# Log decays kept whole and summed over tokens by plain float32 products on TensorE

### Which function is being tuned?

```python
log_alpha = jax.nn.log_sigmoid((za @ w_alpha + b_alpha).astype(jnp.float32)) / B_GATE_NORM
# gla_chunk_causal, chunks of 64 tokens, 4 heads, key dim 64
cum = jnp.cumsum(la, axis=2)
total = cum[:, :, -1]
k_dec = kc * jnp.exp(total[:, :, None] - cum)
kv = jnp.einsum('bcshk,bcshv->bchkv', k_dec, vc)
decay = jnp.exp(total)
def step(state, inp):
    d, u = inp
    state = d[..., None] * state + u
    return state, state
```

### What was edited?

The log decays `la` get two buffers and go to TensorE as they are, in float32. The high copy on ScalarE and the low subtraction on VectorE are gone. The products of the sums are taken once for each pair and matrix instead of twice, in plain float32, with the constant matrices in plain float32. The first product from pair 3 on (`all_r` with `earlier`) stays float32r. The wait for the low part becomes a wait for `la`, and from pair 2 on VectorE waits for the sums two pairs earlier before it overwrites a buffer. The start of the next region in SBUF is set by hand so that its place is kept; two mask copies fewer are made on VectorE.

```diff
@@ def decay_sums(p):
-                hi, lo = la_of(p)
-                pe.wait_ge(la_lo_ready, p + 1)
+                pe.wait_ge(la_ready, p + 1)
...
-                parts = (hi, lo)
                 if p >= SUMMED_FROM:
...
                 elif p:
-                    for part in la_of(p - 1):
-                        mm(c_acc[:], upto_r[:], part, start=False, stop=False, skip_group_check=True)
-                        mm(c_acc[:, 0:256], all_r[:], part[:, 1], start=False, stop=False, skip_group_check=True)
-                for part in parts:
-                    mm(c_acc[:], later_r[:], part, start=p == 0 and part is hi, stop=False, skip_group_check=True)
-                    last = mm(c_acc[:, 256:512], all_r[:], part[:, 0], start=False, stop=part is lo, skip_group_check=True)
+                    before = la_of(p - 1)
+                    mm(c_acc[:], upto, before, start=False, stop=False, skip_group_check=True)
+                    mm(c_acc[:, 0:256], every[:], before[:, 1], start=False, stop=False, skip_group_check=True)
+                these = la_of(p)
+                mm(c_acc[:], later, these, start=p == 0, stop=False, skip_group_check=True)
+                last = mm(c_acc[:, 256:512], every[:], these[:, 0], start=False, stop=True, skip_group_check=True)
                 last.then_inc(c_full, 1)
@@ def own_chunk_sums():
-                pe.wait_ge(la_lo_ready, PAIRS)
-                for part in (la_own_hi, la_own_lo):
-                    mm(ps_t[1][:], suffix_r[:], part[:], start=part is la_own_hi, stop=part is la_own_lo)
+                pe.wait_ge(la_ready, PAIRS)
+                mm(ps_t[1][:], suffix, la_own[:], start=True, stop=True)
@@ def log_decay(p, meanwhile=lambda: None):
-                dst = la_own if own(p) else la
+                dst = la_of(p)
                 dve.wait_ge(log_ready, p + 1)
-                if p:
-                    dve.wait_ge(la_lo_ready, p)
+                if p >= 2:
+                    dve.wait_ge(c_full, p)
...
                 meanwhile()
-                dve.wait_ge(la_hi_ready, p + 1)
-                hi, lo = la_of(p)
-                V.tensor_tensor(lo[:] if own(p) else lo, dst[:], (hi[:] if own(p) else hi).bitcast(F32), ALU.subtract).then_inc(la_lo_ready, 1)
@@ block.scalar
-            def log_decay_high(p):
-                act.wait_ge(la_ready, p + 1)
-                hi, _ = la_of(p)
-                if p >= 2 and not own(p):
-                    act.wait_ge(c_full, p)
-                A(hi[:] if own(p) else hi, la_own[:] if own(p) else la[:], ACT.Copy).then_inc(la_hi_ready, 1)
```

More of the change, by code:

```diff
@@ L186, in build @@
     wkz_raw = place("wkz_raw", [P, KB, KZ], at=early_at)
-    la = place("la", [P, 2, 256])
-    la_hi = place("la_hi", [P, 2, 2, 256], F32R)
-    la_lo = place("la_lo", [P, 2, 2, 256], F32R)
+    la = place("la", [P, 2, 2, 256])
     kd_odd = place("kd_odd", [P, 2, 256])
+    cursor[0] = early_at + 12 * D
     put = packer(early_at, cursor[0])
@@ L211, in build @@
     earlier = place("earlier", [LOW_RANK_AT[1] + 1, 256], F32R)
-    la_own_hi = place("la_own_hi", [P, 2, 256], F32R)
-    la_own_lo = place("la_own_lo", [P, 2, 256], F32R)
     ksum = place("ksum", [P, 256])
@@ L221, in build @@
     tables = place("tables", [P, sum(TABLES.values())])
-    later_r = place("later_r", [P, P], F32R)
-    upto_r = place("upto_r", [P, P], F32R)
+    every = place("every", [P, P])
     all_r = place("all_r", [P, P], F32R)
-    suffix_r = place("suffix_r", [P, P], F32R)
     ones = place("ones", [P, P])
@@ L274, in build @@
         h_scaled h_hi_ready h_ready
-        acc_full kz_ready w_al_cleared w_al_hi_ready w_al_ready zaT_full zaT_hi_ready zaT_ready z_full log_ready la_ready la_hi_ready la_lo_ready
+        acc_full kz_ready w_al_cleared w_al_hi_ready w_al_ready zaT_full zaT_hi_ready zaT_ready z_full log_ready la_ready
         c_full c_read earlier_ready kd_ready g_done g_read ksum_ready ksum_full ksum_row_ready
@@ L288, in build @@
      h_scaled, h_hi_ready, h_ready,
-     acc_full, kz_ready, w_al_cleared, w_al_hi_ready, w_al_ready, zaT_full, zaT_hi_ready, zaT_ready, z_full, log_ready, la_ready, la_hi_ready, la_lo_ready,
+     acc_full, kz_ready, w_al_cleared, w_al_hi_ready, w_al_ready, zaT_full, zaT_hi_ready, zaT_ready, z_full, log_ready, la_ready,
      c_full, c_read, earlier_ready, kd_ready, g_done, g_read, ksum_ready, ksum_full, ksum_row_ready,
@@ L348, in la_of @@
     def la_of(p):
-        return (la_own_hi, la_own_lo) if own(p) else (la_hi[:, p % 2], la_lo[:, p % 2])
+        return la_own[:] if own(p) else la[:, p % 2]
     def kz_of(s):
@@ L1083, in _ @@
             V.tensor_tensor(w_al[low, :], w_al_raw[low, :], w_al_hi[low, :].bitcast(F32), ALU.subtract).then_inc(w_al_ready, 1)
-            V.tensor_copy(later_r[:], later)
-            V.tensor_copy(upto_r[:], upto)
-            V.tensor_copy(suffix_r[:], suffix)
+            V.tensor_scalar(every[:], ones[:], 1.0 / 16.0, None, ALU.mult)
             V.tensor_scalar(sink8, sink8, SINK_SCALE, None, ALU.mult)
@@ L1105, in log_decay @@
             def log_decay(p, meanwhile=lambda: None):
-                dst = la_own if own(p) else la
+                dst = la_of(p)
                 dve.wait_ge(log_ready, p + 1)
-                if p:
-                    dve.wait_ge(la_lo_ready, p)
-                V.scalar_tensor_tensor(dst[:].rearrange("p i n -> p (i n)"), logits(p)[:], 0.0, lscr[:].rearrange("p i n -> p (i n)"),
+                if p >= 2:
+                    dve.wait_ge(c_full, p)
+                V.scalar_tensor_tensor(dst.rearrange("p i n -> p (i n)"), logits(p)[:], 0.0, lscr[:].rearrange("p i n -> p (i n)"),
                                        ALU.min, ALU.subtract).then_inc(la_ready, 1)
                 meanwhile()
-                dve.wait_ge(la_hi_ready, p + 1)
-                hi, lo = la_of(p)
-                V.tensor_tensor(lo[:] if own(p) else lo, dst[:], (hi[:] if own(p) else hi).bitcast(F32), ALU.subtract).then_inc(la_lo_ready, 1)
             def weighted_keys(p):
@@ L1129, in sum_so_far @@
                 dve.wait_ge(c_full, p + 1)
-                link(V.scalar_tensor_tensor(earlier_sum[:], c_acc[0:1, 256:512], 16.0, la[0:1, 1, :], ALU.mult, ALU.add))
+                link(V.scalar_tensor_tensor(earlier_sum[:], c_acc[0:1, 256:512], 16.0, la_of(p)[0:1, 1, :], ALU.mult, ALU.add))
                 link(V.tensor_copy(earlier[0:1, :], earlier_sum[:]))
@@ L1600, in _ @@
             cols_high(7)
-            log_decay_high(0)
             log_terms(1)
-            log_decay_high(1)
             weights(0)
@@ L1614, in _ @@
             log_terms(2)
-            log_decay_high(2)
             cols_high(9)
@@ L1629, in _ @@
                 log_terms(p - 1)
-                log_decay_high(p - 1)
                 if 2 * p + 3 < BLOCKS:
```

### What did one profiled run look like?

How to read it: one execution, slowest core, us unless ns; L and a number is a source line. 1 busy time by engine, 2 the same in 40 slices (tenths; PEclk the granted TensorE clock), 3 DMA queues, 4 the chain that set the end, 5 groups by cost and what they waited for, 6 DMA issues and landing times.

```text
span 356.0 us, 4649 instructions; the slowest of 8 cores (346.8 to 356.0 us)
## 1 busy us (share of the span) xinstructions
PE 312.0 (88%) x1750; PEld 251.4 (71%) x1750; DVE 222.7 (63%) x459; ACT 166.3 (47%) x301; POOL 19.2 (5%) x17
## 2 busy tenths in 40 slices
PE   2129997898999999959999989989999999999991
PEld 2128996865646667637799868887777888777891
DVE  1677585747367888951647576574578254757745
ACT  2436225877156672442652565524464435544312
POOL 0000000000000000000000102100000000224121
PEclk9756899699999999987999998999999999999997
DMA  7999909987757498000062460035563469556103
GB/s 174 318 323 330 314 18 270 298 305 281 234 199 274 120 290 360 0 0 2 1 236 77 164 226 10 2 102 178 193 206 98 171 196 336 183 172 194 41 2 118
DMA packets 17274, 62.45 MB, mean 175 GB/s; under 512 B 1970, under 2 KB 2148, under 8 KB 16996
## 3 DMA queue, kind: packets, MB, share of 16 engines
q1 hardware_dynamic: 16692, 60.58, 52.1%
q10 hardware_dynamic: 560, 1.57, 1.4%
HBM read 61.10 MB, written 1.05 MB: 175 GB/s over the span
## 4 chain that ended last, share of the span: by engine, by line
PE 58%; DVE 17%; DMA 10%; ACT 8%; issue 3%; POOL 2%; SPq 1%; DVEq 0%; POOLq 0%; ACTq 0%
PE bank L535 14%; PE bank L537 13%; PE bank L536 13%; PE bank L643 7%; DMA ada_scale<-in_ada_t 5%; DMA w_raw<-in_w_panels 3%; DVE w_lo L1153 3%; DMA xr_raw<-in_x_rows 2%; POOL tmp L514 2%; PE bank L572 1%; ACT w_hi L1527 1%; DVE xt_lo L1020 1%; DVE ada_scale L976 1%; ACT squares L1503 1%; DVE gate_tiles L976 1%
## 5 line engine op out<-in xcount | busy, mean ns | idle before, releaser
L1153 DVE TENSOR_TENSOR w_lo<-w_raw,w_hi 128x1024 fp32r<-128x1024 f32 x52 | 62.8, 1241 | 36.7 <-ACT w_hi L1527 36.6
L1527 ACT ACTIVATE w_hi<-w_raw 128x1024 fp32r<-128x1024 f32 x52 | 52.5, 1053 | 8.9 <-DMA w_raw<-in_w_panels 8.9
L535 PE MATMUL bank<-wkz_hi,xt_hi 128*128 128x272 f32 x96 | 31.8, 332 | 17.0 <-DVE xt_lo L1020 16.6
L535 PE MATMUL bank<-w_hi,h_hi 128*128 128x512 f32 x112 | 45.2, 404 | 0.0
L537 PE MATMUL bank<-w_hi,h_lo 128*128 128x512 f32 x112 | 43.8, 391 | 0.0
L536 PE MATMUL bank<-w_lo,h_hi 128*128 128x512 f32 x112 | 43.7, 390 | 0.0
L535 PEld LDWEIGHTS bank<-wkz_hi,xt_hi 128*128 128x128 f32 x96 | 20.9, 218 | 18.8 <-DVE xt_lo L1020 14.9
L537 PE MATMUL bank<-wkz_hi,xt_lo 128*128 128x272 f32 x96 | 30.4, 316 | 0.0
L536 PE MATMUL bank<-wkz_lo,xt_hi 128*128 128x272 f32 x96 | 30.3, 316 | 0.0
L643 PE MATMUL bank<-xr_raw,kd 128*128 128x512 f32 x64 | 28.9, 596 | 0.0
L535 PEld LDWEIGHTS bank<-w_hi,h_hi 128*128 128x128 f32 x112 | 21.2, 189 | 4.6 <-issue 0.7
(11 more groups left out here) (248 smaller groups left out, 658.0 us busy)
## 6 DMA issues: line engine op xcount, KB each, us to landing
w_raw<-in_w_panels SPq DMA_DIRECT2D x52, 512.0 KB, 5.4
xt_raw<-in_x_cols SPq DMA_DIRECT2D x12, 512.0 KB, 12.1
xr_raw<-in_x_rows SPq DMA_DIRECT2D x12, 512.0 KB, 6.0
gate_tiles<-in_ada_t SPq DMA_DIRECT2D x8, 512.0 KB, 7.3
ada_shift<-in_ada_t SPq DMA_DIRECT2D x3, 1024.0 KB, 13.9
ada_scale<-in_ada_t SPq DMA_DIRECT2D x2, 1024.0 KB, 14.2
xt_raw_more<-in_x_cols SPq DMA_DIRECT2D x4, 512.0 KB, 7.9
h_raw<-in_x_own SPq DMA_DIRECT2D x1, 1280.0 KB, 7.0
```

Source lines behind the costliest of these rows:

```text
L535: mm(o, a_hi, b_hi, start=start, stop=False)
L1153: V.tensor_tensor(w_lo[:, r], w_raw[:, r], w_hi[:, r].bitcast(F32), ALU.subtract).then_inc(w_ready, 1)
L1527: A(w_hi[:, q % RING], w_raw[:, q % RING], ACT.Copy).then_inc(w_hi_ready, 1)
```

### What were the times without the change?

| | before |
|---|---|
| time, median of 3 | 356.76 us |
| profiled execution, its own time | 357.77 us |
| its span, slowest core | 356.0 us |
| PE busy | 312.0 us (88%) |
| DVE busy | 222.7 us (63%) |
| ACT busy | 166.3 us (47%) |
| PE, 60 to 160 us of the span, summed from the windows | 89.2 us of 100 |

### What did the forecast say?

The prediction took TensorE to set the pace, busy 89.2 of the scan's 100 us. Longer products 5.8, less waits 1.3 and mask copies 0.2, gave about 4.3 us more: 361.1 us, range 358.8 to 363.2 us.

### Faster or slower?

New time over old: 1.0101, so slower.

The changed kernel takes 360.34 us (median of 20 runs) against 356.62 us for the kernel before (20 runs): 3.72 us more. The ratio is 1.0101, with a 95% interval from 1.0084 to 1.0118.

The account below looks back on a forecast made before the run.

Parts of the forecast that it names:

- longer products on TensorE: Sums of the scan and the own chunk: plain float32 products claimed to add 5.8 us to TensorE.
- a removed wait: TensorE's standing for the low part of the log decays: 1.3 us gained in two places, 1.1 us in the larger.
- both large terms: On TensorE: 5.8 us more by plain float32 products, 1.3 us less by ended waits for the low part.
- one reading of the waits: Sums of the scan's pairs: outside two places, TensorE was said to reach them after the low part was there.
- The own pair's sums: Own chunk sums: from 2 x 0.23 to 0.86 us on TensorE, 0.4 us more.
- nine sets of products: Scan sums: one set in pairs 0 and 3 to 6, two in pairs 1 and 2; 5.4 us more.
- the two mask copies: Early small copies no longer made: worth under 0.3 us, entered as 0.2 us less.
- The strongest other way: Scan loop through three engines: seven pairs give back 1 us each, 355.5 us; faster by over 0.5% had chance 0.05.

### Why was the prediction right?

The forecast was 361.1 us, 4.3 us more than the 356.76 us known then, by longer products on TensorE less a removed wait; measured were 360.34 us, 3.7 us more. Direction, mechanism and both large terms held. The sum was 0.6 us too high, and one reading of the waits was incomplete (below).

**The main cause is the plain float32 product, which holds TensorE nearly four times as long as a float32r one (0.86 us against 0.23 us for 512 columns), while only half as many are made.** With the split of the log decays into a high and a low part absent in both kernels, going from two float32r products to one plain product stretched the scan on core 3, the slowest, from 82.40 to 87.14 us, first exponential to last, 4.74 us more for eight sets of 512 and 256 columns. That is 0.59 us a set where 0.6 us was forecast (0.86 + 0.43 us against 2 x 0.34 us). It shows as 1.2 us in the two pairs with two sets and 0.6 us in each of the four with one. The Trainium skill, page "FP8 and Floating Point Precision", section "TensorE Precision Notes", says that true FP32 takes four passes through the array; the trace agrees nearly, with 0.86 us for 512 plain columns beside 0.23 us between starts in float32r, 3.7 times as long.

**The split's removal was worth the waits it ended, not its work.** The forecast took only TensorE's waits for the low part as a gain, 1.3 us. Some 10 us of ScalarE and VectorE instructions went, and between the first exponential and the last 1.45 us were gained: 1.15 us at pair 3 and 0.33 us at pair 4, the two places where TensorE had stood waiting for the low part (1.08 and 0.26 us in the timeline). Taking the split away from the old products (and with it the low part) and putting it back beside the new ones gave the same 1.45 us on core 3, at the same two pairs. ScalarE's wait for the sums went from 14.0 to 29.6 us, so the freed time became idle time.

**What the forecast read incompletely** is the first pair. It said that in all pairs but two TensorE reached the sums after the low part was there. That is so on core 3, from which it was read. On core 6 of the kernel before TensorE waited 0.54 us for the low part in pair 0 as well. With the split put back beside plain products it waited up to 2.03 us there in one execution and 2.41 us in another, on cores where ScalarE's high copy stood behind a load that came late. So the split is worth 1.45 us on core 3 and, on some cores and executions, more; what that does to the time of the slowest core was not measured by itself.

**The own pair's sums** cost 0.4 us more as forecast. From their start to the next product of the key sum it is 4.22 us before (186.93 to 191.15 us) and 4.63 us after (189.98 to 194.61 us). Together with the scan that is 4.74 - 1.45 + 0.41 = 3.70 us, beside 3.72 us by the medians. That they meet so closely is in part luck, because this sum has no term for pair 0.

**What was off.** The forecast counted nine sets of products. The ninth, of pair 0, got longer as well: on core 3 it is 0.83 us from its start to the second key product behind it before (69.47 to 70.30 us) and 1.42 us after (69.04 to 70.46 us). With these 0.59 us the terms read from the traces sum to 4.3 us, as forecast, while the interval of the ratio allows 3.0 to 4.2 us. The 0.6 us between this sum and the medians are not placed. A part can be the wait for the low part in pair 0, which the change ended on some cores; 0.2 us were forecast for the two mask copies, and no run isolates them.

**The strongest other way did not happen.** It said that a loop through three engines, relieved by 1.3 us a pair, would give back 1 us in each of seven pairs. Without the split and with the old products, four of six distances between pairs stayed within 0.02 us on core 3. TensorE's longest wait in the scan, 4.0 us at its end, was not shortened either: it ended 3.99 us behind the last exponential in both. One reservation stays: that kernel's time was about 3 us lower (0.9872 to 0.9950 of before, and 0.9826 to 0.9952 in a first run), more than its scan shows, and some 1.5 us of it is unexplained.

### What carries over to other kernels?

In this kernel, splitting an operand into two float32r parts cost work on two engines that had time to spare, and two products; keeping it whole cost one plain product of nearly four float32r lengths (0.86 against 0.23 us). Where TensorE paces the stage, count TensorE's length first, and credit the removed helper work only with the waits that the trace shows behind it. Look for these waits on all cores: the one in the first pair was 0.54 us on one core before and absent on the slowest. To see an effect of a few tenths of a microsecond in a long pipeline, measure the distance between repeated marks in the traces; here the end time of the slowest core varied by more (356.0 to 357.6 us for the kernel before on one chip). And see what lies outside the marks: pair 0 lay outside these.

### What did the runs show of the hardware that was not expected?

The distance marks repeat far better than the times. The stretch from the first to the last exponential was 87.08 to 87.18 us on all eight cores of one execution, while their whole spans ran from 349.3 to 357.9 us, mostly from the 62.0 to 69.8 us before the first mark. The agreement is not general: where the products were made shorter still (float32r once), it was 79.98 and 79.99 us on two cores, but 80.90 and 81.13 us on two others.

Around the end of a wait of 4.0 us TensorE's granted clock was 0.50 to 0.56 over 5 us, at or near the 1.2 GHz level, and the time that it took to return to 1.00 differed between executions of like work: the next 5 us were granted 0.76 in one and 0.92 in another. The Trainium skill, page "TensorE: Matmul & The Clock Gate", section "What's actually happening", says that the throttled state is the default and activity releases it; the trace agrees, with the fall behind the wait and the rise while the projections run. In the profiled execution of the kernel before the clock stood at 0.83 from 210 to 220 us, and from its own sums to its end core 3 took 169.1 us, where the changed kernel took 168.1 us with 0.4 us more work; this hid part of the difference between the two profiled spans.
